# Eighteen of the first hundred dot products of a retrieval layer given to GpSimd and ScalarE, with four more row buffers and the dots placed anew

## The chip, the cores and the metric

One program runs on one core of a Trainium2 chip. The metric is device time in microseconds. Each time given for a kernel is the median of several runs, and one more execution is profiled. All arithmetic of the part studied here is in float32.

## What is computed

The reference is a decoder layer for 512 tokens of 1024 channels: a mixer (pooling and differential attention), then a feed-forward part that retrieves experts (PEER). Only the second part matters here:

```python
h2 = rms_norm(x, norm_ffn_gain) * (1 + scale_f) + shift_f
q  = (h2 @ w_query).reshape(T, 8 heads, 2 halves, 128)
s  = einsum('thpd,pkd->thpk', q, sub_keys)             # 2 x 128 scores a head
sv, si = top_k(s, 16)                                  # of each half
cand   = sv[:, :, 0, :, None] + sv[:, :, 1, None, :]   # 256 pairs
top_s, top_pos = top_k(cand, 16);  idx = the pair's row, of 16384;  g = softmax(top_s)
pre = einsum('td,thkd->thk', h2, down[idx])            # 128 dot products a token
w   = g * gelu(pre)
out = einsum('thk,thkd->td', w, up[idx])               # 128 weighted rows a token
x  += gate_f * out;  return rms_norm(x, final_norm_gain)
```

## The kernel before

The four blocks of 128 tokens are treated in two ways. For blocks 2 and 3 (`DT` = 256 tokens) TensorE multiplies with the whole table of experts, in 128 tiles of 128 experts: first all tiles of `down` (L848), then all tiles of `up` (L861). SyncE streams the tiles, 512 KB each, through the four buffers of `stream`. For blocks 0 and 1 GpSimd gathers the chosen rows with an indirect DMA (L1841): one gather g brings one row of 4 KB for each of the 128 tokens of a block, 512 KB in all, into a buffer of `ring`. There are 256 gathers of `down` (128 a block) and then 256 of `up`. This text calls a gather "row g".

A row of `down` is turned into one number a token by a fused multiply and sum on VectorE, the dot (`dots`, L1587): `ring[slot] * h2row`, with the sum in `pre`. A buffer is free for a later gather when its dot is done. The plan in `place_down` gives the first 110 rows seven buffers (`EARLY_SLOTS`), the later ones five (`STEP_SLOTS`).

VectorE also chooses the experts. Each half of the tokens has eight `stage1` steps (the best 16 of 128 scores: MAX8, FIND_INDEX8 and MATCH_REPLACE8, each with one input from SBUF), and each block has one `stage2` (the 16 best pairs, and then the index, by `unpair` and by elementwise work on `hot16`). The rows of block 0 can be gathered as soon as `stage2(0)` has made `idx`. From then on the dots are dealt out between the pieces of the routing by a credit: `fill(us)` adds the length of the piece just written, and each `ROUTE_PER_DOT` (1.2) of it buys one dot. The pieces add up to 111.5, so 92 dots stand before the end of the routing. Then come `DOTS_EXP` = 4 dots, four softmaxes and `DOTS_PICK` = 14 dots, 110 in all, and then the first `one_hots`.

TensorE's tiles of `down` run meanwhile. Tile i needs `ge_ready` of tile i-2: ScalarE has taken the product with Gelu into `wmat[:, i]`. At i = `EXP_AT` = 58 ScalarE waits for the end of the routing and takes four exponentials, and the Gelu of tile 58 stands behind them. At tile 61 (`PICK_AT`) TensorE transposes the picks. After tile 64 (`SPREAD_AT`) a quad of four tokens is woven in behind each tile: `one_hots` (VectorE, L1749), `weighted_hots` (ScalarE, L1144 and L1149) and `routing_matrix` (TensorE, L835). VectorE does two dots a step there (`STEP_DOTS`), and one more each `MORE_DOTS` = 4 steps. When `LATE_DOTS` = 254 dots are done it signals `w_ready`, on which the tiles of `up` wait; the two last dots follow. The gathers of `up` then go through nine buffers, each as soon as the last dot on its buffer is done.

GpSimd executes the gathers in order. Earlier it has done eight subtractions of 128x2048 (`wlo_make`, L1856), both inputs in SBUF. `wmat` grows from 12 KB up by 1 KB a tile, and `hT_hi` and `wlo`, which lay at 52 to 84 KB, are no longer used once `queryA` is done.

Of the kernel before, what the change touches and what calls it, by code (L numbers as in the profile page):

```python
# [6 lines left out]
P = 128  # L7
# [15 lines left out]
GB = 2  # L23
# [4 lines left out]
URING = 9  # L28
EARLY_SLOTS = (0, 1, 2, 3, 8, 9, 10)
STEP_SLOTS = (0, 1, 2, 3, 8)  # L30
PAIRS = 72
EXP_AT = 58
PICK_AT = 61
DOTS_EXP = 4
SPREAD_AT = 64
STEP_DOTS = 2
MORE_DOTS = 4
DOTS_PICK = 14
EARLY_DOTS = 110
LATE_DOTS = 254  # L40
POOLED = 8
ROUTE_PER_DOT = 1.2
HALF = {"queryA": 0, "queryB": 1}
HT = S // 2
SUM_PE = tuple(range(219, 252, 3))
# [88 lines left out]
def quads_at(i):  # L134

    return [q for q, step in enumerate(QUAD_STEP) if step == i]


def summed(g):
# [66 lines left out]
def layer(nc, consts, chans, rows, xT_d, pos_d, subk_d, ada_d, wdram, downT, down, up, x1d, gated, out):  # L206
# [4 lines left out]
    with ExitStack() as ctx:  # L211
# [104 lines left out]
        def scratch(name, shape, dt=f32, upto=132):  # L316
# [17 lines left out]
        h2row = place("h2row", [P, GB, D], f32, 140)  # L334
        stream = place("stream", [P, RING, D], f32, 164)
        ring = [place(f"ring{n}", [P, D], f32, kb)
                for n, kb in enumerate((180, 184, 188, 192, 148, 152, 156, 160, rope_at, 132, 136))]
        bias_row = place("bias_row", [P, D], f32, 197)
        at = [196.0]
        picked = scratch("picked", [P, DB, 3, P], f32, 199)  # L340
# [94 lines left out]
        w_ready = sem("w_ready")  # L435
        ring_in = [sem(f"ring_in{n}") for n in range(len(ring))]
        dot_done = sem("dot_done")
        pre_ready = sem("pre_ready")
        gel_ready = sem("gel_ready")
        sum_done = sem("sum_done")  # L440
# [37 lines left out]
        def place_down():  # L478

            late = LATE_DOTS + len(STEP_SLOTS)  # L480
            for g in range(GB * P):
                slots = EARLY_SLOTS if g < EARLY_DOTS else STEP_SLOTS if g < late else range(URING)
                slot = min(slots, key=lambda n: at_slot[n][-1] if at_slot[n] else -1)
                down_prior.append(at_slot[slot][-1] if at_slot[slot] else None)
                down_slot.append(slot)
                down_round.append(len(at_slot[slot]) + 1)
                at_slot[slot].append(g)

        place_down()


        def w_done(eng, n):
# [384 lines left out]
        def _(act):  # L877
# [245 lines left out]
                        score_out(*score_before(stage, c))  # L1123
            score_out(15)

            def exponentials(n):
                act.wait_ge(logit_ready, n + 1)
                dst = share[:, n, :] if n < GB else picked[:, n - GB, 2, :]
                act.activation(dst, dst, ACT.Exp).then_inc(exp_done, 1)
# [32 lines left out]
            for i in range(ET):  # L1162
                if i == EXP_AT:
                    act.wait_ge(routes_done, 1)
                    for n in range(TB):
                        exponentials(n)
                if i == PICK_AT + 1:
                    for b in range(DB):
                        pick_out(b)
                act.wait_ge(tile_used, i + 1)  # L1170
                now = 4 * quads_before(i)
                if now:
                    if now > 4 * quads_before(i - 2) and quads_before(i - 1):
                        act.wait_ge(gel_used, sum(1 for m in range(i - 1) if quads_before(m)))
                    act.activation(gel_tmp[:, i % 2, 0:now], bank[:, 4 + i % 2, 0:now], ACT.Gelu)
                if now < DT:
                    act.activation(wmat[:, i, now:DT], bank[:, 4 + i % 2, now:DT], ACT.Gelu)  # L1177
                act.drain()  # L1178
                act.sem_inc(ge_ready, 1)
                for q in quads_at(i + 1):  # L1180
                    weighted_hots(q)
                for q in quads_at(i):
                    copy_rest(q, i)
# [25 lines left out]
        def _(dve):  # L1209
# [372 lines left out]
            def dots(count, upto=GB * P):  # L1582

                for g in range(done[0], min(done[0] + count, upto)):
                    b, k, slot = g // P, g % P, down_slot[g]
                    dve.wait_ge(ring_in[slot], 16 * down_round[g])
                    dve.tensor_tensor_reduce(out=ring[slot][:, :], in0=ring[slot][:, :],  # L1587
                                             in1=h2row[:, b, :], scale=1.0, scalar=0.0, op0=ALU.mult,
                                             op1=ALU.add, accum_out=pre[:, b, k:k + 1]).then_inc(dot_done, 1)
                    done[0] = g + 1  # L1590

            credit = [0.0]
            def fill(us):

                credit[0] += us
                while credit[0] >= ROUTE_PER_DOT:
                    credit[0] -= ROUTE_PER_DOT
                    dots(1)

            def top16(vals, at_, src, fill):  # L1600

# [236 lines left out]
        def _(pool):  # L1838
# [24 lines left out]
            def partners(n):  # L1863
# [5 lines left out]
                for row, partner in ((0, ROT // 2), (ROT // 2, 0), (HD, HD + ROT // 2), (HD + ROT // 2, HD)):  # L1869
                    pool.dma_start(q_rot[row:row + ROT // 2, n % 2, :], q_raw[partner:partner + ROT // 2, n % 2, :])\  # L1870
                        .then_inc(rot_in[n % 2], 16)

            wlo_first()
            w_done(pool, FIRST["branchP"] + 3)
            pool.memset(q_rot[:, :, :], 0.0)
# [5 lines left out]
            for g in range(GB * P):  # L1881
# [3 lines left out]
                if g == 0:  # L1885
                    pool.wait_ge(x1_stored, 16)
                if down_prior[g] is not None:
                    pool.wait_ge(dot_done, down_prior[g] + 1)
                elif RING <= down_slot[g] < 8:
                    pool.wait_ge(gmm, DT // 4)  # L1890
                gather(down, b, k, down_slot[g])
            for g in range(GB * P):
                b, k, slot = g // P, g % P, g % URING
                if g >= URING:
# [2 lines left out]
                elif not at_slot[slot]:  # L1897
                    pool.wait_ge(gmm, DT // 4)
                else:
                    pool.wait_ge(dot_done, at_slot[slot][-1] + 1)  # L1900
                gather(up, b, k, slot)


# [67 lines left out]
```

## Time and profile before

| | us |
|---|---|
| median of 3 runs | 1730.22 (1728.87 to 1730.78) |
| the profiled execution | 1729.32 |
| its span in the profile | 1727.5 |

| engine | busy us | share of the span |
|---|---|---|
| TensorE (PE) | 1604.2 | 93% |
| VectorE (DVE) | 1266.0 | 73% |
| ScalarE (ACT) | 536.4 | 31% |
| GpSimd (POOL) | 675.1 | 39% |

The profile lists 499.18 MB moved at a mean of 289 GB/s. The shares are means over stages with different limits: the mixer until about 500 us, queries and scores until 676 us, the tiles of `down` to 1202 us and those of `up` to about 1655 us, with gathers alone after that. The rows further down are therefore mostly of single stretches. Times in them count from the start of the span. "Idle before" is the time in which an engine waited just ahead of an instruction, and the arrow names what ended it.

### The profile page before, as it was taken

To read this page: it belongs to the slowest core of one execution; us is meant where nothing else is said; L and a number is where in the kernel's file an instruction comes from. 1 tells how busy PE (TensorE), PEld (TensorE's weight loads), DVE (VectorE), ACT (ScalarE), POOL (GpSimd) and SP (SyncE) were. 2 spreads that over 40 slices of the span, in tenths; PEclk is the share of its full clock that TensorE was granted. 3 is DMA by queue.
4 is the path that set the end of the run, shared out by engine and by line. 5 is a ranking of instruction groups with operands and counts; after the bars stand their busy time and mean duration, and the time that the engine had idled before them with its cause. 6 is when DMAs were issued, how large, how long until landed. Compare 5 with 4: busy or idle time off the path is not lost.

```text
span 1727.5 us, 20418 instructions
## 1 busy us (share of the span) xinstructions
PE 1604.2 (93%) x6936; PEld 1175.7 (68%) x6936; DVE 1266.0 (73%) x2419; ACT 536.4 (31%) x1347; POOL 675.1 (39%) x590
## 2 busy tenths in 40 slices
PE   4998999998998999999977999998999998999963
PEld 2887877776886998888866988997444443444421
DVE  6776556778466687999996888999566665676687
ACT  3432245454623612111115888876000000000000
POOL 0000121110002604534575666666744544456464
PEclk8999999999999999999988999999999999999997
DMA  8424422235332438999998999999999999999997
GB/s 334 182 87 160 151 67 78 79 102 195 143 113 86 172 122 299 376 342 351 391 335 327 382 393 392 391 390 379 360 409 409 409 409 411 409 410 409 409 411 283
DMA packets 126280, 499.18 MB, mean 289 GB/s; under 512 B 15456, under 2 KB 15840, under 8 KB 115808
## 3 DMA queue, kind: packets, MB, share of 16 engines
q0 software_dynamic: 75776, 269.52, 40.3%
q1 hardware_dynamic: 50400, 228.35, 34.5%
q8 instruction: 56, 0.92, 0.2%
q14 instruction: 48, 0.39, 0.1%
HBM read 492.04 MB, written 4.72 MB: 288 GB/s over the span
## 4 chain that ended last, share of the span: by engine, by line
DVE 30%; DMA 29%; PE 25%; POOL 5%; issue 4%; ACT 3%; DVEq 3%; SPq 0%; ACTq 0%
DMA ring<-in_up,idx 22%; DVE ring L1587 9%; DMA ring<-in_down,idx 7%; PE bank L559 6%; PE bank L560 5%; PE bank L561 5%; POOL ring L1841 5%; PE bank L848 4%; DVE accum L1830 2%; DVE acc_ada L1222 2%; PE bank L835 1%; ACT whi L884 1%; DVE wlo L1247 1%; DVE hot L1694 1%; DVEq L1256 1%
## 5 line engine op out<-in xcount | busy, mean ns | idle before, releaser
L848 PE MATMUL bank<-h2T,stream 128*128 128x256 f32 x2048 | 457.4, 382 | 9.6 <-ACTq L1178 9.6
L861 PE MATMUL bank<-stream,wmat 128*128 128x512 f32 x1024 | 444.7, 597 | 11.5 <-DMA stream<-in_up 7.0
L1830 DVE SCALAR_TENSOR_TENSOR accum<-ring,share,accum 128x1024 f32<-128x1024 f32 x245 | 314.6, 1284 | 178.1 <-DMA ring<-in_up,idx 175.1
L1841 POOL DMA_INDIRECT ring<-in_down,idx x256 | 326.4, 1275 | 271.0 <-DVE pre L1587 185.3
L848 PEld LDWEIGHTS bank<-h2T,stream 128*128 128x128 f32 x2048 | 387.2, 192 | 60.7 <-issue 9.9
L861 PEld LDWEIGHTS bank<-stream,wmat 128*128 128x128 f32 x1024 | 196.1, 192 | 259.4 <-issue 246.9
L1841 POOL DMA_INDIRECT ring<-in_up,idx x256 | 274.9, 1074 | 230.8 <-DVE accum L1830 191.7
L1587 DVE CUSTOM_DVE_ANT_0 ring<-ring,h2row 128x1024 f32<-128x1024 f32 x256 | 307.7, 1220 | 40.0 <-DMA ring<-in_down,idx 36.1
L559 PE MATMUL bank<-hT_hi,whi 128*128 128x512 f32 (+1 forms) x504 | 190.1, 377 | 12.1 <-DVE hT_lo L1289 9.5
L561 PE MATMUL bank<-hT_hi,wlo 128*128 128x512 f32 (+1 forms) x504 | 185.1, 367 | 0.0
L560 PE MATMUL bank<-hT_lo,whi 128*128 128x512 f32 (+1 forms) x504 | 184.8, 367 | 0.0
L1856 POOL TENSOR_TENSOR wlo<-raw,whi 128x2048 fp32r<-128x2048 f32 x8 | 37.2, 4655 | 203.2 <-ACT whi L884 203.2
L559 PEld LDWEIGHTS bank<-hT_hi,whi 128*128 128x128 f32 x504 | 97.0, 192 | 27.4 <-issue 11.9
L1190 ACT ACTIVATE junk<-yrow 128x1024 f32<-128x1024 f32 x4 | 4.2, 1056 | 347.4 <-DVE yrow L1805 347.4
L1247 DVE TENSOR_TENSOR wlo<-raw,whi 128x2048 fp32r<-128x2048 f32 x36 | 82.5, 2291 | 39.4 <-ACT whi L884 38.3
L884 ACT ACTIVATE whi<-raw 128x2048 fp32r<-128x2048 f32 x45 | 86.0, 1912 | 75.6 <-PE bank L561 71.5
L561 PEld LDWEIGHTS bank<-hT_hi,wlo 128*128 128x128 f32 x504 | 96.7, 192 | 15.8
L1149 ACT ACTIVATE h2T<-h2T,gT,gneg 128x128 f32<-128x128 f32 x256 | 105.5, 482 | 5.0 <-issue 0.3
L560 PEld LDWEIGHTS bank<-hT_lo,whi 128*128 128x128 f32 x504 | 97.1, 193 | 14.1 <-issue 0.2
L1177 ACT ACTIVATE wmat<-bank 128x256 f32<-128x256 f32 (+21 forms) x128 | 42.1, 329 | 190.7 <-PE bank L848 190.6
L1870 POOL DMA_DIRECT2D q_rot<-q_raw x64 | 33.1, 524 | 134.7 <-ACT q_raw L984 134.4
L1144 ACT ACTIVATE h2T<-cst,ijT 128x128 f32<-128x128 f32 x256 | 81.8, 390 | 6.5
(228 smaller groups left out, 1833.6 us busy)
## 6 DMA issues: line engine op xcount, KB each, us to landing
stream<-in_downT SPq DMA_DIRECT2D x128, 512.0 KB, 6.7
stream<-in_up SPq DMA_DIRECT2D x128, 512.0 KB, 6.8
raw<-in_ada SPq DMA_DIRECT2D x16, 1024.0 KB, 4.9
raw<-in_w_query SPq DMA_DIRECT2D x16, 1024.0 KB, 4.9
ada_raw<-in_ada SPq DMA_DIRECT2D x8, 1024.0 KB, 16.5
raw<-in_w_xp SPq DMA_DIRECT2D x4, 1024.0 KB, 12.8
raw<-in_w_gateA SPq DMA_DIRECT2D x4, 1024.0 KB, 4.8
raw<-in_w_branchP SPq DMA_DIRECT2D x4, 1024.0 KB, 4.8
```

The source lines that it names most:

```text
L559: pe.matmul(dst, lhi, rhi, start=first, stop=False)
L560: pe.matmul(dst, lhi, rlo, start=False, stop=False)
L561: return pe.matmul(dst, llo, rhi, start=False, stop=last)
L848: last = pe.matmul(bank[:, 4 + i % 2, 0:DT], stream[:, i % RING, k * P:(k + 1) * P], h2T[:, k, GB * P:S], start=(k == 0), stop=(k == KT - 1))
L861: last = pe.matmul(bank[:, 2 * tb + half, :], wmat[:, i, tb * P:(tb + 1) * P], stream[:, (ET + i) % RING, half * S:(half + 1) * S], start= ...
L884: act.activation(whi[:, n % 2], raw_w(n), ACT.Copy).then_inc(hi_ready, 1)
L1144: act.activation(h2T[:, 4 * par + n, P:2 * P], cst[:, C_IOTA:C_IOTA + P], ACT.Abs, bias=ijT[:, b, 0, t0 + n:t0 + n + 1])
L1149: last = act.activation(h2T[:, 4 * par + n, P:2 * P], h2T[:, 4 * par + n, P:2 * P], ACT.Relu, bias=gT[:, b, t:t + 1], scale=gneg[:, b, t:t ...
L1247: dve.tensor_tensor(wlo[:, n % 2], raw_w(n), whi[:, n % 2].bitcast(f32), ALU.subtract)\
L1587: dve.tensor_tensor_reduce(out=ring[slot][:, :], in0=ring[slot][:, :], in1=h2row[:, b, :], scale=1.0, scalar=0.0, op0=ALU.mult, op1=ALU.ad ...
L1830: dve.scalar_tensor_tensor(accum[:, b, :], ring[slot][:, :], share[:, b, k:k + 1], accum[:, b, :], ALU.mult, ALU.add).then_inc(sum_done, 1)
L1841: pool.indirect_dma_start(out=ring[slot][:, :], out_offset=None, in_=table, in_offset=bass.IndirectOffsetOnAxis(ap=idx[:, b, k:k + 1], axi ...
```

## The change

- 18 rows (14, 19, ..., 99) get no dot on VectorE. GpSimd multiplies such a row with `h2row` in place (`product`), right behind the issue of the gather five later (`POOL_LAG`), and ScalarE copies the product onto itself with the sum into `pre` (`product_sum`), behind the Gelu of a tile that a formula names (`sum_tile`).
- Rows below 80 may also use four more buffers at 60 to 76 KB. They are free from the end of `queryA`, and ScalarE waits for their last rows before it writes `wmat[:, 48]`.
- Waits for a free buffer now go to whichever engine summed the row (`wait_dotted`).
- The first seven units of `fill` buy nothing (`FIRST_CREDIT`), then a dot costs 1.15. A call that comes to one of the 18 rows skips it and does the next. So 108 rows are past at the end of the routing, 90 of them by VectorE. `DOTS_EXP` is 3 and `DOTS_PICK` 9, which makes `EARLY_DOTS` 120.
- The extra dot comes each 8 steps, which leaves 136 rows for the 64 steps and none behind `w_ready` (`LATE_DOTS` = 256).

```diff
-DOTS_EXP = 4
+FIRST_CREDIT = -7.0
+DOTS_EXP = 3
-MORE_DOTS = 4
-DOTS_PICK = 14
-EARLY_DOTS = 110
-LATE_DOTS = 254
+MORE_DOTS = 8
+DOTS_PICK = 9
+POOL_DOTS = tuple(range(14, 100, 5))
+POOL_LAG = 5
+WIDE_SLOTS = (11, 12, 13, 14)
+WIDE_DOTS = 80
+WIDE_END = 48
+EARLY_DOTS = 120
+LATE_DOTS = 256
-ROUTE_PER_DOT = 1.2
+ROUTE_PER_DOT = 1.15
+def dotted(g):
+
+    if g in POOL_DOTS:
+        return "act", POOL_DOTS.index(g) + 1
+    return "dve", g + 1 - sum(1 for m in POOL_DOTS if m <= g)
+
+def sum_tile(g):
+
+    return max(0, int((-24 + 1.98 * (g + POOL_LAG)) / 3.46) + 1)
-                for n, kb in enumerate((180, 184, 188, 192, 148, 152, 156, 160, rope_at, 132, 136))]
+                for n, kb in enumerate((180, 184, 188, 192, 148, 152, 156, 160, rope_at, 132, 136, 60, 64, 68, 72))]
-                slots = EARLY_SLOTS if g < EARLY_DOTS else STEP_SLOTS if g < late else range(URING)
+                slots = EARLY_SLOTS + WIDE_SLOTS if g < WIDE_DOTS else EARLY_SLOTS if g < EARLY_DOTS else STEP_SLOTS if g < late else range(URING)
+            def product_sum(g):
+
+                slot, n = down_slot[g], POOL_DOTS.index(g)
+                act.wait_ge(prod_ready, n + 1)
+                act.activation(ring[slot][:, :], ring[slot][:, :], ACT.Copy,
+                               accum_out=pre[:, g // P, g % P:g % P + 1]).then_inc(act_dotted, 1)
...
                 act.wait_ge(tile_used, i + 1)
+                if i == WIDE_END:
+                    for slot in WIDE_SLOTS:
+                        wait_dotted(act, at_slot[slot][-1])
...
                 act.sem_inc(ge_ready, 1)
+                for g in POOL_DOTS:
+                    if sum_tile(g) == i:
+                        product_sum(g)
...
                 for g in range(done[0], min(done[0] + count, upto)):
+                    done[0] = g + 1
+                    if g in POOL_DOTS:
+                        continue
...
-                    done[0] = g + 1
-            credit = [0.0]
+            credit = [FIRST_CREDIT]
...
-                    dots(1)
+                    dots(2 if done[0] in POOL_DOTS else 1)
+            def product(g):
+
+                slot = down_slot[g]
+                pool.wait_ge(ring_in[slot], 16 * down_round[g])
+                pool.wait_ge(act_emptied, emptied("h2tok", 2 * GB - 1)[1])
+                pool.tensor_tensor(ring[slot][:, :], ring[slot][:, :], h2row[:, g // P, :], ALU.mult)\
+                    .then_inc(prod_ready, 1)
...
                 if down_prior[g] is not None:
-                    pool.wait_ge(dot_done, down_prior[g] + 1)
+                    wait_dotted(pool, down_prior[g])
+                elif down_slot[g] in WIDE_SLOTS:
+                    w_done(pool, QUERY + POOLED - 1)
...
                 gather(down, b, k, down_slot[g])
+                if g - POOL_LAG in POOL_DOTS:
+                    product(g - POOL_LAG)
```

## Rows read from the trace of the kernel before

**Rows 1.** Busy time of each engine by stretch, with granted clock and DMA

```profile
core 0: us, PE busy (x) PEld busy (x) DVE busy (x) ACT busy (x) POOL busy (x), PEclk, DMA share, GB/s
680.00:883.00 203.00, 203.00 (x942) 178.72 (x941) 191.83 (x639) 23.56 (x59) 98.78 (x81) 1.00 0.96 358
883.00:925.00 42.00, 23.19 (x98) 19.56 (x98) 31.92 (x62) 12.16 (x36) 26.37 (x21) 0.80 0.95 352
925.00:1202.00 277.00, 276.21 (x1510) 248.43 (x1510) 249.61 (x471) 219.88 (x684) 186.28 (x140) 0.99 0.99 382
1202.00:1220.00 18.00, 13.54 (x31) 6.10 (x30) 10.48 (x17) 0.89 (x4) 7.85 (x8) 0.81 0.69 256
```

**Rows 2.** Timeline of TensorE around tile 64: start, length, instruction, idle before

```profile
893.41 6.11 PE L848 MATMUL bank<-h2T,stream 128*128 128x256 f32 x16 [9.57 <-ACTq L1178]
923.23 2.07 PE L835 MATMUL bank<-h2T 128*128 128x128 f32 x8 [9.24 <-DVE h2T L1749]
930.49 1.05 PE L835 MATMUL bank<-h2T 128*128 128x128 f32 x8
934.84 1.05 PE L835 MATMUL bank<-h2T 128*128 128x128 f32 x8
```

**Rows 3.** Timeline of ScalarE: its wait for the routing, and the first quad

```profile
890.64 0.51 ACT L1129 ACTIVATE share<-share 128x128 f32<-128x128 f32 x2 [11.86 <-DVEq L1709]
912.41 1.65 ACT L1149 ACTIVATE h2T<-h2T,gT,gneg 128x128 f32<-128x128 f32 x4
```

**Rows 4.** Timeline of VectorE: first dot, first dot past the routing, first one-hots

```profile
663.54 1.23 DVE L1587 CUSTOM_DVE_ANT_0 ring<-ring,h2row 128x1024 f32<-128x1024 f32 x1 [8.59 <-DMA ring<-in_down,idx]
890.73 1.23 DVE L1587 CUSTOM_DVE_ANT_0 ring<-ring,h2row 128x1024 f32<-128x1024 f32 x1 [0.16 <-issue]
891.88 1.22 DVE L1587 CUSTOM_DVE_ANT_0 ring<-ring,h2row 128x1024 f32<-128x1024 f32 x1
922.46 0.71 DVE L1749 TENSOR_TENSOR h2T<-cst,ijT 128x512 f32<-128x512 f32 x1
```

**Rows 5.** Timelines of GpSimd and VectorE where GpSimd subtracts (L1856)

```profile
547.72 4.76 POOL L1856 TENSOR_TENSOR wlo<-raw,whi 128x2048 fp32r<-128x2048 f32 x1 [10.30 <-ACT whi L884]
547.64 5.12 DVE L1569 SCALAR_TENSOR_TENSOR h2T<-x1T,scaleF,rms 128x256 f32<-128x256 f32 x2
561.91 1.66 DVE L1569 SCALAR_TENSOR_TENSOR h2T<-x1T,scaleF,rms 128x256 f32<-128x256 f32 x4
595.09 4.60 POOL L1856 TENSOR_TENSOR wlo<-raw,whi 128x2048 fp32r<-128x2048 f32 x1 [5.33 <-ACT whi L884]
596.56 0.87 DVE L1619 MAX8 top_v<-s_all 128x8 f32<-128x128 f32 x4
```

**Rows 6.** Timeline of VectorE in a stage1 step: the work between dots

```profile
741.84 0.08 DVE L1587 DVE_READ_ACCUMULATOR2_ANT pre<- 128x1 f32 x1
742.05 0.87 DVE L1604 MAX8 top_v<-s_all 128x8 f32<-128x128 f32 x4
744.06 1.20 DVE L1587 CUSTOM_DVE_ANT_0 ring<-ring,h2row 128x1024 f32<-128x1024 f32 x1
```

**Rows 7.** Timeline of GpSimd: the first gather, and one behind two-input work

```profile
653.90 1.06 POOL L1841 DMA_INDIRECT ring<-in_down,idx  x1 [47.55 <-DVE idx L1711]
691.18 3.05 POOL L1841 DMA_INDIRECT ring<-in_down,idx  x1 [0.30 <-issue]
```

**Rows 8.** The page's groups: a pass of ScalarE over a row, with its sum

```profile
L1190 ACT ACTIVATE junk<-yrow 128x1024 f32<-128x1024 f32 x4 | 4.2, 1056 | 347.4 <-DVE yrow L1805 347.4
```

**Rows 9.** Timelines of VectorE, GpSimd and TensorE at the change to up

```profile
1205.81 1.23 DVE L1587 CUSTOM_DVE_ANT_0 ring<-ring,h2row 128x1024 f32<-128x1024 f32 x1 [0.20 <-DMA ring<-in_down,idx]
1207.14 53.04 PE L861 MATMUL bank<-stream,wmat 128*128 128x512 f32 x117 [4.46 <-DVEq L1779]
1212.00 0.97 POOL L1841 DMA_INDIRECT ring<-in_up,idx  x1 [8.20 <-DVE pre L1587]
```

**Rows 10.** Busy time by stretch, columns as in Rows 1, in the tiles of up

```profile
1300.00:1400.00 100.00, 100.00 (x235) 44.27 (x234) 62.12 (x49) 0.00 (x0) 48.64 (x49) 1.00 1.03 409
```

More of the change, by code:

```diff
@@ L437, in layer @@
         dot_done = sem("dot_done")
+        prod_ready = sem("prod_ready")
+        act_dotted = sem("act_dotted")
         pre_ready = sem("pre_ready")
@@ L489, in layer, with wait_dotted @@
         place_down()
+        def wait_dotted(eng, g):
+            who, n = dotted(g)
+            eng.wait_ge(act_dotted if who == "act" else dot_done, n)
         def w_done(eng, n):
@@ L1899, in _ @@
                 else:
-                    pool.wait_ge(dot_done, at_slot[slot][-1] + 1)
+                    wait_dotted(pool, at_slot[slot][-1])
                 gather(up, b, k, slot)
```

## The prediction

> **What bounds the kernel now.** I read the stretches first. From 680 to 883 us TensorE is busy all the time and VectorE for 191.83 of 203 us; from 925 to 1202 us TensorE again leaves nothing; between them, from 883 to 925 us, it is busy for 23.19 of 42 us at a mean clock of 0.80, and at the change from `down` to `up` DMA moves only 256 GB/s [rows 1]. In the tiles of `up` it moves 409 GB/s without a break, with 49 gathers a 100 us [rows 10]. So the last stage is bound by DMA, the two long stretches before it by TensorE, and what can be had lies in the two seams. Whatever the first seam gives moves everything behind it, since the tiles behind it follow each other every 4.35 us.
>
> TensorE's timeline tells what the first seam waits for. It stands for 9.57 us ahead of tile 60, released by ScalarE, then for 9.24 us ahead of the first quad, released by VectorE [rows 2]. ScalarE had itself waited 11.86 us for the end of the routing, at 890.64 us [rows 3]. VectorE comes to its first one-hots at 922.46 us, 31.8 us after that end [rows 4]. Hence the routing's end on VectorE, called R, is the number that decides: 890.6 now.
>
> **R after the change, without a price for sharing.** VectorE waited 8.59 us for its first row, which landed at 663.54 [rows 4]. Now seven units of routing come first: the pieces written reach 8.3 units at the first dot, 6.8 of them past the point (654.95) where it stood waiting, so it comes there at about 661.8 and waits 1.8. Saved: 6.8 us. By the credit, 90 dots of VectorE stand ahead of R for 92; a dot takes 1.15 us from start to start (890.73 to 891.88) [rows 4], so 2.3 us are saved. The offload itself saves nothing more: the 18 rows that GpSimd takes let the count of rows at R rise from 92 to 108. R would be 890.6 - 6.8 - 2.3 = 881.5.
>
> **From R to the first quad.** On VectorE 18 dots (20.7 us) stood there, some 3.4 us of softmax, and about 7.6 us of waiting for rows. Now there are 12 dots: 17.4 us without waits, 25 with the same waits. On ScalarE and TensorE nothing changes: exponentials, tiles 60 to 64 and the hots of the first quad end at 912.41 + 1.65 = 914.06 [rows 3], 23.4 us behind R. TensorE too was ready at 923.23 - 9.24 = 913.99 [rows 2]. This path is now the longer one. The first quad starts at R + 23.4 in place of 923.23: 904.9 if R is 881.5. That is 18.3 us earlier. It also starts without an idle time ahead of it: from the first quad to the second it took 7.26 us, from the second to the third 4.35 [rows 2]. The 2.9 us between go with the idle time after which the clock was low.
>
> **What the products cost VectorE.** This is the term that decides. GpSimd's product reads two operands in SBUF, and so does a dot. The trace has no such pair, but it has near ones: while GpSimd subtracted (4.76 us, two inputs), two VectorE instructions with two SBUF inputs took 5.12 us together, and four of the same took 1.66 us without it. The second was held for about 4.3 us, until GpSimd had ended. MAX8, with one input, took its 0.87 us beside a subtraction [rows 5]. The other way round, a gather's issue takes 3.05 us in place of 1.06 where two-input work of VectorE stands [rows 7]. The bounds: nothing, if the dot isn't held, and 2.3 us (half of 4.6, since a product is half as wide) for each of the 18, 42 us, if all of it falls on dots.
>
> The Trainium skill, SBUF — State Buffer, section Who interferes with whom, has this as a rule: a VectorE instruction with two SBUF inputs and a GpSimd instruction that reads SBUF exclude each other, and the later one is blocked until the other ends. These rows agree; for the fused dot no row shows it. By the rule the dots pay as the next paragraph has it; without it the first rival holds.
>
> Between the bounds I go by what VectorE does when a product comes. In `stage1` some 1.2 us of one-input work stand between dots, at times twice that (2.2 us between the end of one and the start of the next) [rows 6]. GpSimd issues a gather when a dot ends (about 1.2 us) and then wants the product, so it mostly finds the next dot running, starts at its end, and holds the following one for 2.3 - 1.2 = 1.1 us, or for nothing where the work between is double; if it starts in the work between, it holds the dot for up to 1.7. I take 1.0 us for the 13 products that fall into `stage1` or the sorting part of `stage2`. In the last part of each `stage2` (the `fill(6.0)` and the work on `hot16`) nearly everything has two inputs; by the counts of the credit 5 products fall there (rows 14, 19, 74, 79, 99), at 2.0 us each. Sum: 13 + 10 = 23 us. R is then 904.5, 14 us later than now, with 16 more rows past it, and the first quad at 927.9, 4.7 us later than now; the clock gives 2.9 back.
>
> **The second seam.** The last two dots stood behind `w_ready` and row 255 lay in the buffer that the first gather of `up` wants: that gather was issued at 1212.00, 4.9 us behind the first tile of `up` (1207.14), after 8.20 us of waiting [rows 9]. By the new plan row 254 lies in that buffer and is done when the last dot starts, 1.3 us ahead of the tile: 6.2 us earlier against the tiles. As all of the stage behind it is bound by DMA, this counts in full as far as DMA stood idle: 18 x (1 - 256/410) = 6.8 us in that stretch [rows 1], of which some 2 us of start-up stay. Bounds 0 and 6.2; I take 4.8. Behind the last step nothing new stands: two dots a step, as before.
>
> **What is hidden.** ScalarE sums a product in 1.06 us [rows 8], and it was busy for 23.56 of 203 us [rows 1]. Its wait for the product stands ahead of the next Gelu, though, and so of the tile two later. The formula supposes a row each 1.98 us; with R at 904 rows come at about 2.2, and row 99's product about 654 + 104 x 2.2 + 3 = 886, for a Gelu at 863. TensorE would stand there for some 17 us, and then have four tiles (14 us) until tile 60, which waits for the exponentials behind R anyway: 901 against 907. Hidden, with 6 us to spare; without that cover each us counts. GpSimd: 120 gathers at 1.33 us (186.28 us for 140) [rows 1] with 0.3 between, and 18 products of 2.6: 243 us from 653.90 [rows 7], to 897, and 9 us to land; the last row is wanted at R + 16. The last row in the four new buffers is 76, dotted near 835, for a Gelu of tile 48 at 846. In the woven stretch 136 rows for 144 lighten VectorE (249.61 of 277 us) and DMA (382 GB/s), but TensorE sets it: nothing.
>
> **Sum.** 18.3 + 2.9 + 4.8 = 26.0 us gained, less the price of 18 products. At 23 us: 3.0 us. The profiled execution's own 1729.3 becomes 1726.3; it lay 0.9 under the median, so 1727 us. The point from which the change costs time is 26.0 / 18 = 1.44 us a product.
>
> **Rivals.**
> First, the dots are not held, or find gaps (price near 0). For it: the fused dot is no plain elementwise instruction, and no row shows it beside a product. Then DMA is next: at 49 rows a 100 us beside the tile stream [rows 10], 2.04 us a row, row 119 lands at 663.5 + 243 = 906.3 and the quad starts at about 908.5. That gives 14.7, half of the 2.9, and 4.8: 21 us, 1709 us by the median. Against it: the held instruction of rows 5.
> Second, the other side: a product falls on two-input work nearly always and costs 1.9 us of its 2.3. For it: VectorE has 192 of 203 us of work, a dot each 2.4 us, and GpSimd gets its turn where a dot has just ended. 18 x 1.9 = 34 us against 26.0: 8 us slower, 1738 us. It decides from 1.44 us a product on.
> Third, inside the forecast's case: the wait on ScalarE isn't hidden, if rows come later than each 2.25 us. That adds 1 to 5 us: 1728 to 1732.
>
> **How the numbers follow.** The forecast's case (0.8 to 1.5 us a product, 1719 to 1732) has 0.50, the first rival 0.22 (1706 to 1719), the second 0.22 (1732 to 1742), the third 0.06. A measurement of this kernel tells 0.2%, 3.5 us, from no change. Faster than 1726.7 is the first rival and half of the forecast's case: 0.46. Within 3.5 us of 1730.2 are the rest of that case and the third rival: 0.28. Slower: 0.26. The range leaves out the outer ends of both rivals: 1708 to 1738.
>
> **What will show it.** R is where ScalarE's exponentials start: 904 in the forecast, 882 to 886 in the first rival, over 910 in the second. Dots should last over 2 us where a product runs beside them, and the time above 1.22 us, summed, is the price. The first quad should follow R by 23 to 24 us, the second quad the first by 4.4. The first gather of `up` should be issued ahead of the first tile of `up`. I am wrong if dots beside products keep their 1.2 us, if rows come so late that VectorE waits for DMA ahead of the one-hots, or if TensorE stands ahead of a tile of `down` for a sum on ScalarE and still sets the first quad.

## The result and the profile after

The median of four runs is 1740.82 us (1738.57 to 1743.1) against 1729.59 (1728.87 to 1730.78) in four runs of the kernel before: a ratio of 1.0064, interval 1.0047 to 1.0082. The change costs 11.2 us. The forecast had said 1727, the range ended at 1738. The profiled execution took 1743.1 us, the slowest of the four, and its span is 1741.1, against 1729.3 and 1727.5.

The same stretches as in [rows 1] (us; then per engine busy time and instructions; granted clock; DMA share; GB/s):

```profile
680.00:883.00 203.00, 177.28 (x788) 152.30 (x787) 194.63 (x566) 36.12 (x82) 143.84 (x98) 0.96 0.93 336
883.00:925.00 42.00, 35.46 (x153) 30.45 (x152) 38.80 (x69) 8.44 (x18) 32.33 (x20) 0.92 0.90 321
925.00:1202.00 277.00, 274.88 (x1505) 248.02 (x1504) 242.24 (x459) 215.14 (x670) 179.59 (x135) 1.00 0.99 378
```

In the first of them TensorE no longer works all the time (177.28 of 203 us, DMA at 336 GB/s), though VectorE is as busy as ever: VectorE is behind already here, ahead of the seam. The timeline tells what. Its columns are start, length, engine, line, operation, tiles, and in brackets the idle time ahead and what ended it:

```profile
909.64 20.27 PE L873 MATMUL bank<-h2T,stream 128*128 128x256 f32 x80 [6.54 <-ACTq L1213]
946.49 1.16 PE L860 MATMUL bank<-h2T 128*128 128x128 f32 x8 [2.12 <-DVE h2T L1789]
950.95 1.05 PE L860 MATMUL bank<-h2T 128*128 128x128 f32 x8
...
1220.44 1.05 PE L860 MATMUL bank<-h2T 128*128 128x128 f32 x8
1224.61 25.57 PE L886 MATMUL bank<-stream,wmat 128*128 128x512 f32 x55 [3.11 <-DVEq L1819]
...
908.05 1.06 ACT L1155 ACTIVATE ring<-ring 128x1024 f32<-128x1024 f32 x1 [11.43 <-POOL ring L1918]
922.96 0.51 ACT L1161 ACTIVATE share<-share 128x128 f32<-128x128 f32 x2 [1.58 <-DVEq L1749]
...
1223.63 1.68 POOL L1881 DMA_INDIRECT ring<-in_up,idx  x1 [6.42 <-DVE pre L1628]
```

R, the end of the routing, is 922.96 us: 32.3 behind the 890.64 of [rows 3], and 41.5 behind the 881.5 forecast without a price. (The first gather starts at 653.90 us in the kernel before and at 653.70 in this one, so the two can be compared as they stand.) The first quad starts at 946.49, 23.3 us later than in [rows 2]. What lies behind it gained: to the last quad 273.95 us in place of 278.4 (the second quad follows the first by 4.46 us and not by 7.26, so 2.8 of the 4.45 us are the clock's), from there to the first tile of `up` 4.17 in place of 5.51, and from that tile to the end 516.5 in place of 520.4. So 23.3 - 4.5 - 1.3 - 3.9 = 13.6 us, the whole difference of the two spans.

Where VectorE spends the 32 us is told by its groups from 654 us to R (line, engine, operation, tiles, count, then busy us and mean ns of one, then idle time ahead and its releaser). The kernel before (its 93rd dot is the first past R):

```profile
L1587 DVE CUSTOM_DVE_ANT_0 ring<-ring,h2row 128x1024 f32<-128x1024 f32 x93 | 111.6, 1215 | 11.4 <-DMA ring<-in_down,idx 8.6 <-issue 0.2
L1704 DVE TENSOR_TENSOR hot<-hot 128x1024 bf16<-128x1024 bf16 (+2 forms) x18 | 9.0, 502 | 0.9
```

The kernel after:

```profile
L1628 DVE CUSTOM_DVE_ANT_0 ring<-ring,h2row 128x1024 f32<-128x1024 f32 x90 | 134.6, 1511 | 5.8 <-DMA ring<-in_down,idx 3.1
L1744 DVE TENSOR_TENSOR hot<-hot 128x1024 bf16<-128x1024 bf16 (+2 forms) x18 | 13.7, 760 | 0.9
L1659 DVE MAX8 top_v<-s_all 128x8 f32<-128x128 f32 x32 | 7.0, 281 | 0.7
L1918 POOL TENSOR_TENSOR ring<-ring,h2row 128x1024 f32<-128x1024 f32 x18 | 43.7, 2427 | 0.3
```

Ninety dots of 1.22 us would be 109.3 us: 25.3 went into the dots, 4.7 into the work on `hot`, some 8 more into the other two-input steps of `stage2` (`cand`, `best_f`, `picked`). MAX8, with one input, kept its 281 ns. That is 38 us, nearly all of the 41.5.

One product seen close, again the timeline of the kernel after, VectorE and GpSimd:

```profile
746.26 1.21 DVE L1628 CUSTOM_DVE_ANT_0 ring<-ring,h2row 128x1024 f32<-128x1024 f32 x1
748.63 3.53 DVE L1628 CUSTOM_DVE_ANT_0 ring<-ring,h2row 128x1024 f32<-128x1024 f32 x1
840.17 3.35 DVE L1628 CUSTOM_DVE_ANT_0 ring<-ring,h2row 128x1024 f32<-128x1024 f32 x1
886.94 3.15 DVE L1700 SCALAR_TENSOR_TENSOR best_f<-best_sh,best_f 128x128 f32<-128x128 uint32 x1
...
747.75 0.94 POOL L1881 DMA_INDIRECT ring<-in_down,idx  x1 [1.16 <-DVE pre L1628]
748.71 2.36 POOL L1918 TENSOR_TENSOR ring<-ring,h2row 128x1024 f32<-128x1024 f32 x1
839.73 2.72 POOL L1918 TENSOR_TENSOR ring<-ring,h2row 128x1024 f32<-128x1024 f32 x1
887.57 2.36 POOL L1918 TENSOR_TENSOR ring<-ring,h2row 128x1024 f32<-128x1024 f32 x1
```

The dot of 746.26 ends at 747.47, the gather it releases starts 0.28 us later and takes 0.94, and the product follows almost without a gap: 1.24 us behind the dot's end. VectorE has 1.16 us of one-input work there and started its next dot at 748.63, 0.08 ahead of the product. That dot did not come first. It ended at 752.16, 1.09 us behind the product's end (751.07): it was held for the product's whole length. Each of the 18 products met a two-input instruction of VectorE that ended only behind it. In six cases that was a dot begun 0.08 to 0.34 us ahead of the product, in three a dot begun 0.87 to 0.91 us into it. In five the instruction on VectorE had begun 0.71 to 0.91 us ahead: then it kept its length, the product waited for it (2.52 to 2.72 us long, 2.72 at 839.73 behind a dot begun at 839.02), and the next one was held (the dot of 840.17, 3.35 us). The other four fell on short steps of `stage2`. One of them is the instruction of 886.94: it takes 0.29 us elsewhere, began 0.63 us ahead of the product, and was still held until the product's end. So the starts in a trace don't tell which of the two came first.

### The profile page after: what moved, and what is told of

Same layout as the page of the kernel before. It is cut to its first block, busy times and chain, and to the rows that moved or that the text cites. A ratio compares the mean times of both kernels' runs of the same rounds, so it can differ in the third digit from the quotient of the medians.

```text
span 1741.1 us, 20456 instructions
## 1 busy us (share of the span) xinstructions
PE 1608.4 (92%) x6936; PEld 1177.1 (68%) x6936; DVE 1288.9 (74%) x2383; ACT 554.9 (32%) x1383; POOL 724.5 (42%) x608
## 4 chain that ended last, share of the span: by engine, by line
PE 35%; DVE 27%; DMA 24%; issue 4%; ACT 3%; POOL 3%; DVEq 3%; SPq 0%; ACTq 0%
DMA ring<-in_up,idx 22%; PE bank L873 13%; DVE ring L1628 7%; PE bank L584 6%; PE bank L586 5%; PE bank L585 5%; POOL ring L1881 3%; PE bank L860 3%; DVE accum L1870 2%; DMA ring<-in_down,idx 2%; DVE acc_ada L1260 2%; ACT whi L909 1%; DVE wlo L1285 1%; DVEq L1294 1%; DVE att_max L1440 1%
## 5 line engine op out<-in xcount | busy, mean ns | idle before, releaser
L873 PE MATMUL bank<-h2T,stream 128*128 128x256 f32 x2048 | 463.4, 384 | 32.3 <-ACTq L1213 32.2
L1881 POOL DMA_INDIRECT ring<-in_down,idx x256 | 341.4, 1334 | 225.7 <-DVE pre L1628 130.9
L1881 POOL DMA_INDIRECT ring<-in_up,idx x256 | 265.8, 1038 | 239.6 <-DVE accum L1870 204.0
L1628 DVE CUSTOM_DVE_ANT_0 ring<-ring,h2row 128x1024 f32<-128x1024 f32 x238 | 311.7, 1331 | 19.0 <-DMA ring<-in_down,idx 15.6
L1285 DVE TENSOR_TENSOR wlo<-raw,whi 128x2048 fp32r<-128x2048 f32 x36 | 82.5, 2290 | 39.6 <-ACT whi L909 38.5
## 6 DMA issues: line engine op xcount, KB each, us to landing
raw<-in_w_xp SPq DMA_DIRECT2D x4, 1024.0 KB, 12.8
```

What stands on the lines that cost most here:

```text
L873: last = pe.matmul(bank[:, 4 + i % 2, 0:DT], stream[:, i % RING, k * P:(k + 1) * P], h2T[:, k, GB * P:S], start=(k == 0), stop=(k == KT - 1))
L1285: dve.tensor_tensor(wlo[:, n % 2], raw_w(n), whi[:, n % 2].bitcast(f32), ALU.subtract)\
L1881: pool.indirect_dma_start(out=ring[slot][:, :], out_offset=None, in_=table, in_offset=bass.IndirectOffsetOnAxis(ap=idx[:, b, k:k + 1], axi ...
```

## The experiments

**Theories.** A: what costs is GpSimd reading SBUF beside VectorE's two-input instructions, some 2.3 us a product, and without it R is 881 to 884. B: the cost is elsewhere, in the order of dots, the rows in flight or ScalarE's waits, and stays when the product reads nothing. Each of the first six kernels below is the kernel after with the edit shown.

The stages ahead of the first gather are the same in all these kernels, and yet it starts anywhere from 650.47 to 653.90 us. The price of a product is therefore taken from the time between the first gather and R. That is 236.7 us in the kernel before, 269.3 in the kernel after, 230.9 in e1, 229.9 in e2, 250.4 in e5 and 259.2 in e9. Ratios are to the kernel before.

**e1_writes: GpSimd writes, but doesn't read.**

```diff
-                pool.tensor_tensor(ring[slot][:, :], ring[slot][:, :], h2row[:, g // P, :], ALU.mult)\
-                    .then_inc(prod_ready, 1)
+                pool.memset(ring[slot][:, :], 0.0).then_inc(prod_ready, 1)
```

> The kernel after with GpSimd's product replaced by a fill of the same row buffer with zeros: GpSimd only writes and no longer reads SBUF there (the 18 rows' sums are therefore zero). Theory A (GpSimd's reading of SBUF holds every VectorE instruction with two inputs in SBUF for as long as the product lasts, and GpSimd itself never waits): the dots keep 1.2 us each, the routing ends at 882 to 886 us in place of 923, and the first quad starts at 906 to 910. Rival B (GpSimd's own time: the products keep it from issuing gathers and rows come late): the end of the routing moves only by what the fill is shorter than the product; with a fill of about 1 us, 18 x 1.4 = 25 us at most. Rival C (ScalarE's waits for the products set it): the fill is as late as the product was, so little changes, 915 us or later. Time by A: 1741 less about 36 us, no less than 1705; by B 1716 or more; by C about 1738.

Measured: 1705.12 us (1703.67 to 1707.19, 4 runs), ratio 0.9857 (0.9834 to 0.9879). Its windows, groups and timeline:

```profile
680.00:883.00 203.00, 203.00 (x942) 178.57 (x940) 190.80 (x626) 43.56 (x94) 134.68 (x116) 1.00 1.02 401
```

```profile
L1918 POOL MEMSET ring<- 128x1024 f32 x18 | 17.5, 974 | 0.3 <-DMA ring<-in_down,idx 0.3
```

```profile
758.69 1.21 DVE L1628 CUSTOM_DVE_ANT_0 ring<-ring,h2row 128x1024 f32<-128x1024 f32 x1
...
758.97 0.97 POOL L1918 MEMSET ring<- 128x1024 f32 x1
...
884.15 0.51 ACT L1161 ACTIVATE share<-share 128x128 f32<-128x128 f32 x2 [5.99 <-DVEq L1749]
...
906.94 1.13 PE L860 MATMUL bank<-h2T 128*128 128x128 f32 x8 [0.17 <-issue]
```

The dots beside the fills keep their 1.21 us, TensorE works through the stretch again, R is 884.15 and the first quad starts 39.6 us earlier than in the kernel after. The whole order of rows, waits and sums is unchanged, so B falls. But a fill is also shorter than a product (0.97 for 2.43 us).

**e2_none: GpSimd does nothing with the row.**

```diff
+                pool.sem_inc(prod_ready, 1)
```

> The kernel after with the product left out: GpSimd waits for the row and signals, nothing else, and ScalarE sums the bare row (so the 18 sums are those of the rows alone). Theory A: the routing ends at 882 to 886 us, as with a product that only writes. Rival B: the same here; against the run with the fill it would be earlier by about 18 fills. If rows come late for another reason (DMA supply at 2.04 us a row), VectorE waits for rows by 5 us or more before the end of the routing, and the end is at 886 or later. Time by A: 1703 to 1710.

Measured: one run, 1699.42 us, R 881.29, first quad at 902.39.

```profile
881.29 0.51 ACT L1161 ACTIVATE share<-share 128x128 f32<-128x128 f32 x2 [5.05 <-DVEq L1749]
```

R without a price had been forecast at 881.5. The first gather starts at 651.37 us here, though, 2.3 us earlier than in the kernel after. Taken from there the price of 18 products is 269.26 - 229.92 = 39.3 us, 2.19 each, and that of 18 fills 0.9 us, 0.05 each. The time lies below the 1703 to 1710 expected, in part by those 2.3 us. The first quad comes 21.1 us behind R, and ahead of the 908.5 that the first rival had given it from 2.04 us a row: DMA moved 402 GB/s from 680 to 883 and VectorE waited 4.4 us in all for rows.

**e5_oneread: GpSimd copies the row onto itself, one input in place of two.**

```diff
+                pool.tensor_scalar(ring[slot][:, :], ring[slot][:, :], 1.0, None, ALU.mult).then_inc(prod_ready, 1)
```

> The kernel after with GpSimd's product replaced by a copy of the row onto itself times 1.0: it reads one operand in SBUF in place of two and writes as much (so the 18 sums are those of the bare rows). The run with a fill showed that writing alone holds nothing. Theory A1 (any reading of SBUF by GpSimd holds VectorE's two-input instructions for its whole length): dots that meet the copy are longer by the copy's length, and the end of the routing lies at 881 plus 18 lengths of the copy. Theory A2 (it takes two operands): the dots keep 1.2 us and the routing ends at 882 to 885 us.

Measured: one run, 1720.57 us, R 901.82: 20.5 us for 18 by the same measure, 1.14 each, though a copy is longer than a product (2.79 us).

```profile
739.90 2.22 DVE L1628 CUSTOM_DVE_ANT_0 ring<-ring,h2row 128x1024 f32<-128x1024 f32 x1
...
739.98 2.80 POOL L1918 TENSOR_SCALAR ring<-ring 128x1024 f32<-128x1024 f32 x1
...
751.20 2.79 POOL L1918 TENSOR_SCALAR ring<-ring 128x1024 f32<-128x1024 f32 x1
...
752.12 1.23 DVE L1628 CUSTOM_DVE_ANT_0 ring<-ring,h2row 128x1024 f32<-128x1024 f32 x1
```

The dot of 739.90 ends at 742.12, 0.66 us ahead of the copy's end: 1.0 us longer than a dot, not 2.8. The one of 752.12 begins 0.92 us into a copy and keeps its 1.23. So a read of one operand holds the dot for about the first 1.0 to 1.4 us of the copy. Neither of the two forms of the expectation held whole. What in a copy ends the hold was not tried.

**e9_ahead: the product ahead of the gather.** If the place of the product decides, one that starts 0.94 us earlier, in VectorE's one-input work, should cost less.

```diff
-                gather(down, b, k, down_slot[g])
                 if g - POOL_LAG in POOL_DOTS:
                     product(g - POOL_LAG)
+                gather(down, b, k, down_slot[g])
```

> The kernel after with each product ahead of the gather behind which it stood, behind the same wait for a buffer. In the kernel after a gather starts 0.3 us behind the dot that frees its buffer and takes 0.94, so the product starts 1.2 us behind the dot, just where the next dot starts, and all 18 products hold a two-input instruction for 2.0 to 2.6 us. Theory: a product that starts 0.3 us behind a dot ends 2.65 us behind it, and the next dot, wanted 1.24 or 2.2 us behind, is held for 1.4 or 0.45 us: 1.1 in the mean for the 13 products outside the elementwise part of stage2, 2.2 for the other 5, 25 us in place of 39. The routing ends at 907 to 911, the first quad starts at 931 to 935 in place of 946, the time is 1725 to 1731. If the place of a product in GpSimd's queue makes no difference (each product holds VectorE for its length wherever it stands), it is 1741 again.

Measured: 1730.85 us (1728.7 to 1733.53, 10 runs), ratio 1.0003 (0.9991 to 1.0015) where the change has 1.0064: 10 us faster by the order of two calls alone. R was expected at 907 to 911 and is 912.38, a price of 29.3 us (25 expected), 1.63 a product. Its groups, then its timeline:

```profile
L1628 DVE CUSTOM_DVE_ANT_0 ring<-ring,h2row 128x1024 f32<-128x1024 f32 x90 | 125.2, 1407 | 4.5 <-DMA ring<-in_down,idx 1.9
```

```profile
720.50 2.35 POOL L1918 TENSOR_TENSOR ring<-ring,h2row 128x1024 f32<-128x1024 f32 x1 [0.41 <-DVE pre L1628]
722.51 1.42 DVE L1628 CUSTOM_DVE_ANT_0 ring<-ring,h2row 128x1024 f32<-128x1024 f32 x1
789.89 2.51 DVE L1718 CAST top_h<-top_i 128x128 bf16<-128x128 uint32 x2
842.18 1.22 DVE L1628 CUSTOM_DVE_ANT_0 ring<-ring,h2row 128x1024 f32<-128x1024 f32 x1
842.34 3.26 POOL L1918 TENSOR_TENSOR ring<-ring,h2row 128x1024 f32<-128x1024 f32 x1 [3.30 <-DVE pre L1628]
...
912.38 0.51 ACT L1161 ACTIVATE share<-share 128x128 f32<-128x128 f32 x2 [4.68 <-DVEq L1749]
```

Now seven of the 18 products start within 0.1 us of one-input work or inside it and meet a dot 0.8 to 2.1 us later; the two that were met at 2.0 us lengthened it by no more than 0.2. The edit also puts the gather behind the product, some 2.4 us later, but rows came no later for it: VectorE waited 1.9 us for them ahead of R, and 3.1 in the kernel after. A product still costs more than the 1.15 us of the dot that it spares.

**e3_nine: half the products**, rows 14, 24 to 94, with four dots more in place of eight.

```diff
-POOL_DOTS = tuple(range(14, 100, 5))
+POOL_DOTS = tuple(range(14, 100, 10))
```

(Also `MORE_DOTS = 4`, `EARLY_DOTS = 111`, `LATE_DOTS = 255`.)

> The kernel after with nine products (rows 14, 24, ..., 94) in place of eighteen; the 90 dots of VectorE ahead of the routing's end stay, so 99 rows are past there, the woven stretch takes 17 more rows than two a step in place of 8, and one row is left behind it. Theory A (2.1 to 2.3 us of VectorE a product): the routing ends at 881.5 + 9 x 2.3 = 902, 20 us earlier than with eighteen. Under a theory in which only some products cost (those in the elementwise part of the last routing steps), it ends nearer to 912. Time by A: 1721 to 1724.

Measured: one run, 1733.51 us, some 10 above what was expected. VectorE was as forecast: it left the routing at 900.5 us (902 expected), 249.9 behind its first gather, which is 2.22 a product. The rest wasn't:

```profile
900.65 1.22 DVE L1628 CUSTOM_DVE_ANT_0 ring<-ring,h2row 128x1024 f32<-128x1024 f32 x1 [0.16 <-issue]
...
911.11 0.51 ACT L1161 ACTIVATE share<-share 128x128 f32<-128x128 f32 x2
...
911.85 0.28 DVE L1759 TENSOR_REDUCE expsum<-picked 128x8 f32<-128x128 f32 x1 [7.68 <-ACT picked L1161]
```

ScalarE stood up to 12.8 us for a product, came to the exponentials only at 911.11, and VectorE waited 7.68 us for it; the first quad started at 934.25. ScalarE's wait, which the prediction took as hidden, decides here.

**e6_sumlate: ScalarE's sums placed later**, to try that wait in the kernel after itself.

```diff
-1.98 * (g + POOL_LAG)
+2.1 * (g + POOL_LAG)
```

> The kernel after with ScalarE's sums placed for a row each 2.1 us in place of 1.98, so each stands up to three tiles later. In the kernel after TensorE stood some 32 us ahead of tiles for sums on ScalarE, but ScalarE still came to the exponentials 1.6 us before the routing ended; in the run with nine products it came 10 us behind. Theory: while VectorE sets the end at 923 us, this wait is hidden. The stalls ahead of tile 60 shrink by 5 to 12 us and the first quad stays at 946 to 947, the time within 3 us of 1741. If ScalarE's wait set it too, the first quad would come earlier by what the stalls lose.

Measured: one run, 1742.42 us, first quad at 945.07.

```profile
921.99 0.51 ACT L1161 ACTIVATE share<-share 128x128 f32<-128x128 f32 x2 [12.46 <-DVEq L1749]
...
924.76 5.67 PE L873 MATMUL bank<-h2T,stream 128*128 128x256 f32 x16 [23.26 <-ACTq L1213]
```

ScalarE's idle time ahead of the exponentials grew from 1.58 to 12.46 us and R moved by 1.0: in the kernel after the wait is hidden, by 1.6 us.

**The change without its products.** Four kernels keep the four new buffers and place the dots anew, with `POOL_DOTS = ()`. What differs:

```diff
             ROUTE_PER_DOT MORE_DOTS DOTS_PICK EARLY_DOTS LATE_DOTS
e4_noprod    1.15          3         14        107        256
e7_np110     1.13          4         15        110        254
e8_np112     1.13          4         17        112        256
e10_np112b   1.065         4         11        112        256
```

> No products at all, the rest of the change kept: four more buffers until tile 48, seven units of routing ahead of the first dot, a dot for each 1.15, 3 dots and then 14 behind the routing's end, an extra dot each third step, none left behind w_ready. 90 dots of VectorE stand ahead of the routing's end as in the kernel after. Theory A: the routing ends at 882, the first quad starts at 905 to 908 (VectorE has 17 dots behind the end, about as long as the path over TensorE), the second seam gives 4 to 5 us: 1704 to 1708, under both kernels. A rival: 149 rows and 64 tiles in the woven stretch of 278 us are 400 GB/s, near the 409 that DMA moved at its best, so VectorE waits for rows there and holds up the tiles: 1708 to 1716.

> No products; the four buffers and the seven units kept; a dot for each 1.13, which gives 92 dots ahead of the routing's end as in the kernel before, then 3 and 15; the woven stretch and the two rows behind it as in the kernel before (144 rows there, 254). Theory: the run without products lost its 20 us in the woven stretch, where 149 rows and 64 tiles were more than DMA brought. With 144 rows, as before, it runs at 4.35 us a tile. The routing ends at 881 to 884, the first quad starts at 907 to 912 in place of 923, and all of it stays: 1713 to 1719. If the run without products lost it for another reason (the buffers, the credit), this is at 1728 or more too.

> As the run with 110 rows, but 17 dots in place of 15 behind the softmaxes, 112 rows ahead of the woven stretch and none left behind the signal for the tiles of up. Theory: two more dots delay the first quad by 2 us, and the second seam gives back 4 to 5 us, since the first gather of up no longer waits for row 255 behind the signal: 1710 to 1716, and 1 to 3 us under the run with 110 rows. If the seam is worth nothing without the products, 2 us over it.

> No products, 112 rows ahead of the woven stretch as in the run of that name, but 98 of them among the routing (a dot for each 1.065) and 3 and 11 behind it, in place of 92, 3 and 17. Theory: there the first quad waited 12.4 us on VectorE's one-hots, with 8 us of waits for rows among the last dots, while the path over ScalarE and TensorE, 23.4 us behind the routing's end, was idle. Six dots moved ahead put the routing's end at 888.3 and that path at 911.7, and give the rows time: first quad at 911 to 913 in place of 916.3, with little idle time and so no slow clock behind it (2 to 3 us more). Time 1714 to 1719, 3 to 6 us under the run with 92. If the woven stretch's DMA sets the time instead, the gain is lost there and it stays at 1720.

Measured, with the start of the first gather, R, and the start of the first quad and of `up` in the profiled execution:

```
             median (range), runs           ratio (interval)         gather  R       quad    up
e4_noprod    1732.9  (1724.53-1736.34), 10  1.0009 (0.9991-1.0028)   650.47  878.83  910.41  1212.36
e7_np110     1726.26 (1718.26-1729.68), 10  0.997  (0.9953-0.9986)   653.49  883.92  917.09  1203.43
e8_np112     1720.74 (1716.75-1726.07), 6   0.9939 (0.9915-0.9963)   651.12  881.31  916.31  1205.77
e10_np112b   1715.4  (1710.31-1723.16), 6   0.9918 (0.9893-0.9942)   652.25  889.76  913.15  1195.61
```

e4 was expected at 1704 to 1708 by the sum of the prediction and missed it by 25 us: its first quad stands 31.6 us behind R (VectorE waited 6.6 us for rows there) and `up` starts 302 us behind the first quad in place of the 283.9 of before. In its woven stretch

```profile
925.00:1202.00 277.00, 265.33 (x1437) 233.38 (x1436) 239.00 (x456) 214.76 (x661) 175.06 (x139) 1.00 0.99 376
```

TensorE is no longer busy throughout, and VectorE waited 39.8 us for rows, before 20.4. The 149 rows left to it are too many: "TensorE sets it: nothing" holds for 136 rows, not for these. With 144 rows left, as in the kernel before, most of that loss goes: from the first quad to `up` e7 takes 286.3 us and e8 289.5. e7 missed its 1713 to 1719 by 7 us all the same; its first quad came 5 us later than expected, with 7.3 us of waits for rows behind R. e8, expected at 1710 to 1716, missed by 5. Counted from the first gather, its two more dots put the first quad 1.6 us later than in e7 (2 expected). Its first gather of `up` is issued at 1200.79 us, 5.0 ahead of the first tile, in e7 at 1208.29, 4.9 behind, and from that tile to the end e8 takes 516.3 us and e7 520.1. So the second seam is worth some 3.7 us there, forecast at 4 to 5. The medians lie 5.5 us apart, the profiled executions only 1.4, and the two intervals overlap, so the difference of the medians doesn't size it.

e10 spreads the dots so that they follow the rows (98 before R, 11 behind the pick). Counted from the first gather, R is 7.3 us later than in e8, and the first quad 4.3 us earlier.

```profile
913.15 1.16 PE L860 MATMUL bank<-h2T 128*128 128x128 f32 x8 [0.30 <-DVE h2T L1789]
```

Almost no idle time stands ahead of it, the second quad follows at 917.60, 4.45 behind, and VectorE waited 2.6 us for rows between R and the quad. With nothing left out it has the lowest median here, as expected (1714 to 1719): 14 us under the one before, 25 under the change. Its interval overlaps that of e8, though, so which of these two is faster is not shown.

## Why the prediction missed

**Right.** The routing's end decides. The second quad follows the first without the dip of the clock (2.8 of 2.9 us), and the second seam gave 1.3 + 3.9 = 5.2 us (4.8 forecast, bounds 0 to 6.2). That VectorE's two-input work is held while GpSimd reads is what e1 and e5 show, and e9 shows that the moment sets how much. The Trainium skill, SBUF — State Buffer, section Who interferes with whom, says that a VectorE instruction with two SBUF inputs contends with a GpSimd instruction that reads SBUF, and not with one that only writes it. The traces agree: dots beside products take up to 3.79 us, and in e1, where GpSimd only writes, they keep 1.21 us. It also says that a VectorE instruction with at most one SBUF input, outside the two-port modes, does not contend, which MAX8's 281 ns bear out.

**Right by luck.** R without a price, 881.5, looks like the 881.29 of e2. But the first gather of e2 starts 2.5 us earlier than that of the kernel before; counted from there R without a price would be 883.8, and the forecast was 2.3 us too early. The first quad follows R by 23.5 us (23.4 forecast), but not by the path named, the one over ScalarE and TensorE. ScalarE's hots were done at 944.44 us and TensorE was ready at 944.37, 21.4 behind R. The quad waited another 2.1 us for VectorE, which had waited 4.8 us for rows among its 12 dots:

```profile
942.79 1.65 ACT L1181 ACTIVATE h2T<-h2T,gT,gneg 128x128 f32<-128x128 f32 x4
944.60 1.23 DVE L1628 CUSTOM_DVE_ANT_0 ring<-ring,h2row 128x1024 f32<-128x1024 f32 x1 [0.84 <-DMA ring<-in_down,idx]
```

The path over TensorE is shorter than forecast (21.1 us in e2), VectorE's was the longer one, and the two misses cancel. Rows late ahead of the one-hots were one of the prediction's own signs of being wrong.

**The step that failed** is the sum 13 x 1.0 + 5 x 2.0 = 23 us for the price of 18 products. It measures 39.3 us, 2.19 a product, close to the bound of 42 that the prediction had given and not taken. With it the sum is 26.0 - 39.3 = -13.3 us: 1742.6 us for the profiled execution, which took 1743.1. The size came from an assumption on the moment: that GpSimd "mostly finds the next dot running, starts at its end, and holds the following one". Two things in it were off. The gap: a product follows its gather at once, so it begins 1.2 us behind a dot's end, just where VectorE's next dot does. And the order: a dot that by the trace has begun a little earlier is not let finish, as the 3.53 us of 748.63 show; it is held as if it had come second. A start 0.08 us ahead says little by itself, as VectorE's records overlap by as much (a dot of 1.22 us is followed by the next after 1.15), but five more dots begun 0.17 to 0.34 us ahead were held as well.

The Trainium skill, SBUF — State Buffer, section Who interferes with whom, says that whoever issues first gets the shared pair of ports for the whole instruction. Taken by the starts in the trace that doesn't hold here: all six dots begun 0.08 to 0.34 us ahead of a product lost; of the three begun 0.08 to 0.16 us ahead in e9, two lost and one kept its 1.22 us, its product taking 3.26. The instruction of 886.94, begun 0.63 us ahead and 0.29 us long elsewhere, was held too. So what was granted first can't be read off the starts in a trace; whether the order of issue was another stays open. e9 puts the same product 0.94 us earlier, and the price falls from 2.19 to 1.63 us. The evidence for nearly the full price was in the text, in the second rival ("GpSimd gets its turn where a dot has just ended"), which was right in mechanism, put 1.9 us on it and gave 1738 us.

**Beside the sum.** The gain without a price was 26.0 us and e2 shows some 31 (a span of 1696.5 us for 1727.5). The first rival put the first quad at 908.5 us, from 2.04 us a row; e2 has 902.39 and takes 1699.42, 10 us under that rival's 1709, so it too would have missed if the dots hadn't been held. TensorE stood 32 us for sums on ScalarE where 17 were forecast, and the spare ahead of the exponentials, put at 6 us, is 1.6; in e3, where VectorE is done some 20 us earlier, it is gone and VectorE waits 7.7 us. That is most of the 10 us by which e3 lay above what was expected. And e4 shows that the rows left to the woven stretch aren't free: 13 more than in the change, and TensorE stands idle there.

**Open.** From 925 to 1202 us each kernel moves 373 to 385 GB/s at a DMA share of 0.98 or more, against the 409 of `up` [rows 10]. Whether that is the engines, the mix of transfers or the few row buffers there wasn't tried.

## What to carry to other kernels

Work given to GpSimd to relieve VectorE has to be priced by how long it holds VectorE, not by how long GpSimd takes: here a product of 2.4 us spares a dot of 1.15 us and holds VectorE for 2.2. Before moving it, see what VectorE runs at the moment when GpSimd comes free; if that moment is bound to a dot's end and the next dot follows at a fixed distance, the collision is not chance: here all 18 products held something. Try the rest of such a change (buffers, order, number of dots) without the offload. Here that alone was worth 14 us, but only once the dots had been placed to follow the rows; e4, the first such placing, gained nothing. And when stages ahead of the change vary by some us from one execution to the next, measure from a common event, here the first gather.

## What the runs showed that was not expected

- A dot of VectorE begun 0.08 to 0.34 us ahead of GpSimd's product was held until the product ended in all six cases of the kernel after (3.53 us in place of 1.21) and in two of three in e9; a dot begun 0.7 us ahead wasn't, and the product then took 2.72 us in place of 2.36.
- GpSimd's one-input copy of 128x1024 f32 takes 2.79 us, longer than the product of two (2.36), and holds a dot for only its first 1.0 to 1.4 us. A fill of the same size takes 0.97 us and holds no dot.
- Not every one-input instruction is safe beside GpSimd as MAX8 is. In e9 two conversions from uint32 to bf16 that take 0.39 us together took 2.51 beside a product (789.89), and in e1 three shifts of uint32 took 1.35 us beside a fill (796.92) where they take 0.49 in e2.
- The issue of a gather pays too: 0.94 us alone, 1.80 at 740.79 in the kernel after, where it came 0.21 us behind the start of a dot that kept its 1.21 us. Gather and dot meet in the opposite order to product and dot.
